# Moving the low-rank sums and the log-decay arithmetic by one unit within the third projection

### What is the reference?

```python
w_log = -softplus(-(w0 + einsum('nbsl,nlc->nbsc', tanh(wl), w2))) - 0.5
decay = exp(-exp(w_log))
a = sigmoid(a0 + einsum('nbsl,nlc->nbsc', al, a2))
k_dir = k * (1 + (a - 1) * k_a)
# then a scan over the tokens in both directions with r, decay, k_dir, v, kk, kk*a
```

### What was edited?

TensorE's `lora_sums` and ScalarE's `lora_factors` go from u6 to u9 to u7 to u10. ScalarE's key rates go from step 10 to 11 and its two exponentials from steps 12 and 13 to 13 and 14. VectorE's scans go from steps 8 and 9 to 9 and 10. `log_decays` is cut in two: five of its instructions are now `late_decays` in step 11, and the last two stay in `log_decays`, in step 12. No instruction is added or removed.

```diff
-        ZL = {6: range(0, 4), 7: range(4, 8), 8: range(8, 12), 9: range(12, 16)}
+        ZL = {7: range(0, 4), 8: range(4, 8), 9: range(8, 12), 10: range(12, 16)}
...
-                if u == 10:
+                if u == 11:
                     act.wait_ge(zl_used, 16)
                     for c in range(8):
                         S_.activation(BG[:, c, :, 1], aa[:, c].rearrange("p (k t) -> p k t", t=CK), ACT.Identity, bias=one_minus_ka[:, c:c + 1], scale=col("k_a", c)).then_inc(key_rates, 1)
-                if u == 12:
+                if u == 13:
                     act.wait_ge(L_ready, 1)
                     S_.activation(EE, lw, ACT.Exp, scale=-DECAY).then_inc(e_ready, 1)
                     act.wait_ge(e_ready, 1)
-                if u == 13:
+                if u == 14:
                     S_.activation(lw, LL, ACT.Exp, scale=DECAY).then_inc(e_ready, 1)
...
-            def log_decays():
+            def late_decays():
                 link(V.tensor_copy(PC, by64(LL)[:, :, :, CK - 1]))
                 late = slice(3 * CK, 5 * CK)
                 link(V.tensor_tensor(rv, lw[:, :, late], LL[:, :, late], ALU.subtract))
                 link(V.tensor_tensor(by64(rv), by64(rv), PC[:, :, 3:5].unsqueeze(3).to_broadcast([P, 8, 2, CK]), ALU.add))
                 link(V.tensor_scalar(rv[:, :, 0:CK], rv[:, :, 0:CK], unswapped, None, ALU.mult))
                 V.tensor_copy(LL[:, :, 4 * CK:5 * CK], rv[:, :, CK:2 * CK])
+
+            def log_decays():
                 link(V.scalar_tensor_tensor(LL[:, :, 3 * CK:4 * CK], LL[:, :, 3 * CK:4 * CK], swapped, rv[:, :, 0:CK], ALU.mult, ALU.add))
                 V.tensor_tensor(lw, LL, lw, ALU.subtract).then_inc(L_ready, 1)
...
-                if u in (8, 9):
-                    decay_sums(u - 8)
-                if u == 10:
+                if u in (9, 10):
+                    decay_sums(u - 9)
+                if u == 11:
+                    late_decays()
+                if u == 12:
                     log_decays()
```

### What did one profiled run look like?

One profiled execution on the slowest core, in us unless ns is written; L12 is line 12 of the kernel. 1 busy time (PEld: TensorE's weight loads), 2 busy tenths in 40 slices (PEclk: granted clock), 3 DMA queues, 4 the chain that ended last, 5 costly groups with the idle time before them and its releaser, 6 DMA issues.

```text
span 1670.0 us, 34182 instructions; the slowest of 8 cores (1657.3 to 1670.0 us)
## 1 busy us (share of the span) xinstructions
PE 1462.8 (88%) x15070; PEld 1212.6 (73%) x15070; DVE 917.8 (55%) x1312; ACT 678.4 (41%) x968; POOL 179.2 (11%) x174
## 2 busy tenths in 40 slices
PE   7999999999999999999999999897998988723223
PEld 6888888888888888788888888785688868200000
DVE  5555696666555555545545555756665633344442
ACT  4444654455555555444444444555434433200000
POOL 0000000220000000000000000000023211034421
PEclk9999999999999999999999999988999999855555
DMA  7865555666666666556676666767771253799997
GB/s 216 253 196 177 177 152 177 204 201 202 203 202 203 202 203 201 179 190 202 202 228 227 202 201 200 239 208 217 245 242 54 90 185 147 270 330 342 334 342 274
DMA packets 83381, 355.65 MB, mean 213 GB/s; under 512 B 9248, under 2 KB 9632, under 8 KB 70560
## 3 DMA queue, kind: packets, MB, share of 16 engines
q1 hardware_dynamic: 72720, 282.12, 52.9%
q0 software_dynamic: 9216, 67.11, 11.8%
q10 hardware_dynamic: 1296, 4.21, 0.9%
HBM read 353.15 MB, written 0.26 MB: 212 GB/s over the span
## 4 chain that ended last, share of the span: by engine, by line
PE 79%; DMA 11%; DVE 6%; issue 2%; ACT 1%; POOL 1%; SPq 0%; POOLq 0%; ACTq 0%; DVEq 0%
PE ps L1537 21%; PE ps L1538 21%; PE ps L1539 21%; DMA arena<-in_u_tab,arena 5%; PE ps L1857 4%; DMA arena<-in_v_tab,arena 3%; PE ps L1783 2%; DMA arena<-in_w_narrow 1%; DVE arena L1462 1%; POOL arena L833 1%; PE ps L1535 1%; PE ps L1646 1%; DVE sring L850 1%; DMA xT<-in_x 1%; PE ps L2002 1%
## 5 line engine op out<-in xcount | busy, mean ns | idle before, releaser
L850 DVE TENSOR_TENSOR sring<-wring,sring 128x1024 bf16<-128x1024 f32 x418 | 511.5, 1228 | 484.4 <-ACT sring L498 483.7
L498 ACT ACTIVATE sring<-wring 128x1024 bf16<-128x1024 f32 x418 | 438.6, 1052 | 418.8 <-PE ps L1539 392.9
L1537 PE MATMUL ps<-hbuf,sring 128*128 128x256 bf16 x2064 | 564.6, 274 | 2.4 <-DVE aux L1196 1.3
L1538 PE MATMUL ps<-hbuf,sring 128*128 128x256 bf16 x2064 | 564.1, 273 | 0.0
L1539 PE MATMUL ps<-hbuf,sring 128*128 128x256 bf16 x2064 | 564.1, 273 | 0.0
L1537 PE MATMUL ps<-arena,sring 128*128 128x256 bf16 x1280 | 350.0, 273 | 4.0 <-DVE arena L1010 4.0
L1538 PE MATMUL ps<-arena,sring 128*128 128x256 bf16 x1280 | 350.1, 273 | 0.0
L1539 PE MATMUL ps<-arena,sring 128*128 128x256 bf16 x1280 | 350.0, 273 | 0.0
L1537 PEld LDWEIGHTS ps<-hbuf,sring 128*128 128x128 bf16 x2064 | 202.4, 98 | 45.7 <-issue 16.7
L1539 PEld LDWEIGHTS ps<-hbuf,sring 128*128 128x128 bf16 x2064 | 202.5, 98 | 23.9
L1538 PEld LDWEIGHTS ps<-hbuf,sring 128*128 128x128 bf16 x2064 | 202.5, 98 | 23.9
(11 more groups left out here) (408 smaller groups left out, 1164.3 us busy)
## 6 DMA issues: line engine op xcount, KB each, us to landing
wring<-in_w_in SPq DMA_DIRECT2D x136, 512.0 KB, 4.7
wring<-in_mlp_in SPq DMA_DIRECT2D x128, 512.0 KB, 3.8
wring<-in_mlp_out SPq DMA_DIRECT2D x128, 512.0 KB, 3.3
arena<-in_w_narrow SPq DMA_DIRECT2D x36, 512.0 KB, 6.4
wring<-in_w_out SPq DMA_DIRECT2D x32, 512.0 KB, 4.5
wring<-in_w_tail SPq DMA_DIRECT2D x8, 1024.0 KB, 8.4
arena<-in_w_tail SPq DMA_DIRECT2D x8, 1024.0 KB, 8.0
hbuf<-in_w_tail SPq DMA_DIRECT2D x7, 1024.0 KB, 12.9
```

The source lines that it names most:

```text
L498: S_.activation(sv[:, n % RING, 0], wv[:, n % RING], ACT.Copy).then_inc(hi_done, 1)
L850: V.tensor_tensor(sv[:, n % RING, 1], wv[:, n % RING], sv[:, n % RING, 0], ALU.subtract).then_inc(lo_done, 1)
L1537: mm(out, sv[:, b % RING, 0, k], hi(kt)[:, at], start=first, stop=False)
L1538: mm(out, sv[:, b % RING, 0, k], lo(kt)[:, at], start=False, stop=False)
```

### What were the times without the change?

| what | value |
|---|---|
| median of 3 runs | 1673.95 us (1673.47 to 1675.37) |
| the profiled execution, its own time | 1671.76 us |
| its span on the slowest core (core 7) | 1670.0 us |
| spans of the other cores | 1657.3 to 1669.0 us |
| TensorE busy | 1462.8 us, 88% of the span |
| VectorE busy | 917.8 us, 55% |
| ScalarE busy | 678.4 us, 41% |
| the third projection, u2 to the end of n35 | 1053.7 to 1240.0 us |

### What was expected?

TensorE, busy 88% of the span, was taken as the bound, with waits in the third projection. A 10.3 us lead, less 1.3 for longer landings and 0.9 for lost clock, rounded to 8 us: 1673.95 to 1666.0, range 1660.5 to 1673.0.

### Did it help?

The edit hardly moved the run time (-0.35%).

The changed kernel takes 1668.93 us (median of 21 runs, lowest 1665.0), the kernel before, run beside it on the same chips, 1675.49 us (21 runs, lowest 1672.01). Some runs of both lie far above, in a disturbed state of the chip, so the comparison rests on the others: ratio 0.9965, 95% interval 0.9956 to 0.9973. That is 5.9 us, 0.35%, faster. The prediction was 8.0 us faster, 1666.0 us, within 1660.5 to 1673.0.

A forecast was written before the change was run, and what follows sets the result against it.

The forecast's parts named there:

- Low-rank sums later: After u6: lora_sums one unit later run at full clock; n3 then comes late, TensorE idles 3.7 us; lead 5.2 after u8.
- Units u9 to u12: u9 and u10 keep their 9.4 us; lead falls to 4.0 after u11 and 2.5 after u12, with 0.4 idle.
- Log decays in two steps: VectorE steps 11 and 12: n13's idle falls from 5.59 to 0.45 us; leads 9.9 after u13, 11.4 after u15.
- Its term for ScalarE: Step 12: ScalarE comes from the key rates (4.45 us, to 1138.5); n15 lands at 1148.6, idle 1.0 us.
- Short idles and the clock: One chance in two that a short idle drops the clock, costing 1.7 us; 0.9 us taken off the gain.
- The rule against the row: Landing of n3: the skill's rule gives about 4.5 us and a sum near 15; measured rows, 6.4 median, were used.
- Exponentials later: ScalarE's two passes move past two block splits each and cost nothing by themselves; first reader is VectorE's step 18.
- slower: Rival, chance 0.08: with landings of about 9 us, low-clock idles at n11, n15 and n19; 1680 us.
- fast landings: Rival, chance 0.12: narrow blocks land in 4.9 to 5 us, few idles; gain 13 to 15 us, 1659 to 1661.
- gain spent at the narrow blocks: Rival, chance 0.14 together with little done: landings of 7.6 us, short idles cost clock; no measurable change, 1669 to 1673 us.

### Why the prediction came out as it did

The direction and the range held; the size was 8.0 for 5.9. The 1666.0 was also counted from 1673.95, the median of three runs, and with 21 runs the kernel before takes 1675.49. Step by step, leads of core 7 over before at the end of each unit, taken from the starts of the instructions that follow it (0.15 us taken off the changed kernel's times, as its u2 starts that much later):

| end of | forecast lead | measured |
|---|---|---|
| u8 | 5.2 | 3.5 |
| u11 | 4.0 | 2.4 |
| u12 | 2.5 | 2.2 |
| u13 | 9.9 | 8.7 |
| u14 | 7.8 | 6.0 |
| u15 | 11.4 | 9.8 |
| u16 | 10.3 | 8.9 |
| the stage | 8.0 (10.3, less 2.3) | 8.6 |

- **Low-rank sums later: right in kind, one term off.** They ran from 1086.4 at full clock, as forecast, and TensorE then stopped for n3. SyncE's queue shows the issue, at 1087.94 behind b21 (b18 to b21, then n3 and n4):

```profile
1079.03 8.86 SPq L433 DMA_DIRECT2D wring<-in_w_in  x4
1087.94 1.10 SPq L424 DMA_DIRECT2D arena<-in_w_narrow  x2
```

  Its landing took 7.4 us for the 6.4 assumed, and u8 took 7.16 for 6.53 at the low clock. These two make the 1.7 us by which the lead after u8 fell short; at u16 it is still 1.4. Both sizes were inside the bounds that the prediction gave (7.6, and 2.6 more in u8). Its sum had taken off 1.3 for longer landings, about what was lost here. It had taken off 0.9 more for a lost clock, which core 7 didn't need, so that its 8.0 came out near the 8.6 of this core partly by luck.
- **Units u9 to u12: right.** The sums covered u8 to u10, u11 lost about 1.2; n11 came in time on core 7 where 0.4 idle was forecast.
- **Log decays in two steps: right on core 7.** n13 waited 1.24 (forecast 0.45) for 5.59, u13 ran at full clock, n15 waited 1.63 (1.0), n17 none (none), n19 0.67 (0.9). Its term for ScalarE was right too: the 1.0 at n15 was worked out from the end of the key rates, and on core 7 VectorE does idle 1.35 us there for ScalarE. What the prediction did not ask is what the cut of `log_decays` gives by itself. There the key rates hold the step once VectorE does not: 1.5 us of stage, against 5.0 with the key rates cut too.
- **Short idles and the clock: right at one in two.** On core 7 idles of 1.24, 1.63 and 1.76 kept the clock. On core 3 one of 2.44 at n13 did not: the block after it took 1.92 us, and u13 behind it ran at 0.91. Cores 2 and 6 lost it once each too (2.38 at n15, 2.21 at n13), so three of eight cores did.
- **The rule against the row: the row was right.** From the Trainium skill ("DMA: Bandwidth & Descriptors", "Anatomy of one DMA — SWDGE (gpsimd) path" and "Where 436 GB/s comes from") the prediction had worked out, as an estimate, a landing of about 4.5 us for n3. It took 7.4 here. The fixed part of that estimate, about 2.0 us, is stated there for transfers that GpSimd issues, and n3 goes by SyncE's queue.
- **Exponentials later: no wait behind them in the change, as said,** and costly if left where they were (4.2 us of stage). With early narrow blocks the second one cost the 1.2 us wait that its move to step 16 took away.
- **The term that was mis-sized** is the step from core 7 to the chip, as far as two executions show it. The sum was made on the slowest core of the kernel before, and that was the core that had lost most in this stage: 186.7 us against a mean of 183.3, with the longest n13 wait (5.6 against 2.3 to 4.7 on the other seven). Core 7 gained 8.6 us of stage, forecast 8.0, and lost 2.3 of it again behind the stage (430.0 to 432.3 us). The mean core gained 6.7 us of stage, and the chip 5.9. The slowest core of the next execution is another one (core 3, at 1666.6), so what counts is nearer to the mean than to the core that the page shows. How near stays open: in the change run again the mean core gained 7.9 us of stage, and the chip 9.5, with an interval that holds both 5.9 and 8.0.

Of the rivals, "slower" and "fast landings" did not come; "gain spent at the narrow blocks" describes what bounded the rest: with the blocks early, 12 more us came out of the same change.

### What carries over to other kernels?

When a wait on one engine is moved away, ask which transfer was loaded during it: the time saved by moving work out from behind a stall goes to the next buffer that was issued just in time, and asking for that buffer sooner can be worth more than the move (12 us here against 6.7). When a long step of one engine is cut, look at what the other engines do in the same step, since it was covered. And size an effect on the mean of the cores, not on the slowest core of one execution.

### What did the runs show of the hardware that was not expected?

- A stall of 4 to 6 us cost low clock beside its idle time, and the longest stall did not cost the most. On core 7 the granted clock was 0.50 (the level of 1.2 GHz) for about 10.1 us behind the 4.09 us idle before the low-rank sums, for about 4.5 us behind the 5.59 us idle before n13 (both in the kernel before), and for about 5.9 us behind the 4.76 us idle before n3 in the changed one. The work behind them took 4.9, 2.2 and 2.8 us longer than at full clock.
- The length of a short stall does not settle alone whether the clock falls. On the eight cores of the changed kernel every idle of 0.9 to 1.8 us in this stage, and one of 1.99, was followed by a block and a unit at a granted clock of 1.00; behind five from 2.21 to 2.90 us it fell, to a mean of 0.72 to 0.76 over the next 6.2 us. But with the cut of `log_decays` alone, on core 7, 2.96 us idle before n13 kept the clock, and 1.26 us before n19 lost it (0.72).
- The landing of a 512 KB block varied within a few microseconds of the queue: on core 7 of the changed kernel 5.7 us for b21, 7.4 for n3 behind it, and 8.5 to 10.0 for n4, b22, b23 and n5, issued in the 5 us after that. That more was under way then is the likely reason, but no run separates it. With all narrow blocks asked for sooner their median went from 6.5 to 5.6 us.
